# Expert stage: the first tile's normed rows copied to PSUM between its query steps, and all query steps of the other tiles inside the first tile's slots

## The diff under test

The early step 8 ahead of the slots is gone, and steps 8 to 15 start at slots 0, 11, 22, ... instead of steps 9 to 15 at slots 4, 16, 28, .... ScalarE's copy of the first tile's normed rows to PSUM stands after the scores of the first two steps, no longer after step 8. VectorE's dots of the first tile all read the PSUM copy, the first six too.

```diff
-EARLY = 1
-QUERY_FROM, QUERY_EVERY, HALF_AFTER = 4, 12, 4
+QUERY_EVERY, HALF_AFTER = 11, 4
...
 def late_step(s):
-    step, at = divmod(s - QUERY_FROM, QUERY_EVERY)
-    return (PH + EARLY + step, at) if 0 <= step < PH - EARLY else (None, None)
+    step, at = divmod(s, QUERY_EVERY)
+    return (PH + step, at) if step < PH else (None, None)
...
                 u, row = u_row(tile, s), xn[:, tile, :]
-                if tile in seated_in and s >= SEATED_AT:
+                if tile == FIRST or tile in seated_in and s >= SEATED_AT:
                     dve.wait_ge(seated, 2 * (tile + 1))
                     row = seated_in[tile][:, :]
...
             for n in range(Query.FIRST):
                 query.keep_scores(act, n)
+            act.wait_ge(gained, 1)
+            seat(FIRST)
             for n in range(Query.FIRST, PH):
                 query.copy_queries(act, n)
...
             query.keep_scores(act, PH - 1)
-            for n in range(PH, PH + EARLY):
-                query.copy_queries(act, n)
-                query.keep_scores(act, n)
-            act.wait_ge(gained, 1)
-            seat(FIRST)
             for s in range(SLOTS):
                 spread_slot(s)
...
             query.dots(pe, PH - 1)
-            for n in range(PH, PH + EARLY):
-                query.queries(pe, n)
-                query.dots(pe, n)
             seed(FIRST)
             for s in range(SLOTS):
                 mix(s)
```

## The program it belongs to

```python
def block(xb):
    tb = xb.shape[0]
    qh = (xb @ w_query).astype(jnp.float32).reshape(tb, PEER_HEADS, 2, PEER_HALF)
    scores = jnp.einsum('thpc,hpnc->thpn', qh, keys32)
    val, idx = lax.top_k(scores, PEER_TOPK)
    cand = (val[:, :, 0, :, None] + val[:, :, 1, None, :]).reshape(tb, PEER_HEADS, PEER_TOPK * PEER_TOPK)
    ...
    top_s, pos = lax.top_k(cand, PEER_TOPK)
    ids = jnp.take_along_axis(cand_id, pos, axis=-1).reshape(tb, PEER_HEADS * PEER_TOPK)
    gate = jax.nn.softmax(top_s, axis=-1).reshape(tb, PEER_HEADS * PEER_TOPK)
    u = u_emb[ids]
    act = jax.nn.gelu(jnp.einsum('ted,td->te', u, xb).astype(jnp.float32), approximate=False)
    w = (gate * act).astype(xb.dtype)
    return jnp.einsum('te,ted->td', w, v_emb[ids])
```

## Where the time went without the edit

| what | before |
|---|---|
| measured time, median of 3 | 3032.32 us |
| span of the profiled execution | 3143.4 us |
| TensorE busy (share of the span) | 2513.9 us (80%) |
| VectorE busy | 1811.6 us (58%) |
| ScalarE busy | 976.6 us (31%) |
| GpSimd busy | 1153.0 us (37%) |
| moved by DMA | 586.63 MB, mean 187 GB/s |
| first tile's slots, first dot | 1770 us |
| copy of the first tile's rows to PSUM starts | 1796.13 us |
| last one-tile scores kept by ScalarE | 1782.10 us, 0.38 us long |
| gain multiply of all four tiles ends (VectorE) | 1733.6 us |
| step 8: queries, dots on TensorE | 11.48 us, 1.90 us |
| 1810 to 2060 us: TensorE busy, DMA share | 0.92, 0.96 |

### One profiled run, no edit

How to read it: one execution, slowest core, us unless ns; L and a number is a source line. 1 busy time by engine, 2 the same in 40 slices (tenths; PEclk the granted TensorE clock), 3 DMA queues, 4 the chain that set the end, 5 groups by cost and what they waited for, 6 DMA issues and landing times. The chain is left out here.

```text
span 3143.4 us, 31729 instructions
## 1 busy us (share of the span) xinstructions
PE 2513.9 (80%) x10649; PEld 1759.3 (56%) x10649; DVE 1811.6 (58%) x3538; ACT 976.6 (31%) x2413; POOL 1153.0 (37%) x1001
## 2 busy tenths in 40 slices
PE   6998998898999888999998799976001337999995
PEld 5667888776867777986676544432001235444442
DVE  5664333543212841613562779887877779555555
ACT  4532333223122532423322233332003777111111
POOL 0003233432422123000002266655666643555554
PEclk9999998999998989899658899988555558999998
DMA  3221000222322012221002699998999875999998
GB/s 124 81 68 41 14 14 16 81 82 68 107 70 91 1 41 68 82 81 55 4 1 87 244 363 360 328 354 323 349 375 367 333 287 192 405 402 396 397 398 316
DMA packets 215791, 586.63 MB, mean 187 GB/s; under 512 B 21968, under 2 KB 75632, under 8 KB 215376
## 3 DMA queue, kind: packets, MB, share of 16 engines
q0 software_dynamic: 110592, 402.70, 34.1%
q1 hardware_dynamic: 105040, 181.94, 16.7%
HBM read 582.38 MB, written 2.20 MB: 186 GB/s over the span
## 5 line engine op out<-in xcount | busy, mean ns | idle before, releaser
L2902 POOL DMA_INDIRECT expert_weights<-in_peer_u,expert_ids x384 | 371.6, 968 | 207.2 <-issue 108.1
L3187 PE MATMUL ex_lone<-expert_weights,ex_diag 128*128 128x512 f32 x512 | 246.7, 636 | 65.1 <-ACT ex_diag L3059 47.2
L2962 DVE CUSTOM_DVE_ANT_0 expert_weights<-expert_weights,ex_lone 128x1024 f32<-128x1024 f32 x244 | 282.3, 1217 | 25.2 <-issue 25.2
L3217 PE MATMUL qu_qp<-weights_raw,expert_weights 128*128 128x512 f32 x512 | 244.9, 600 | 7.4 <-DMA weights_raw<-in_peer_v 6.3
L3217 PE MATMUL qu_sp<-weights_raw,expert_weights 128*128 128x512 f32 x512 | 240.6, 592 | 0.0
L3048 ACT ACTIVATE ex_small<-expert_dots 128x1 f32<-128x1 f32 x256 | 51.1, 200 | 558.8 <-DVE expert_dots L2962 496.2
L3187 PEld LDWEIGHTS ex_lone<-expert_weights,ex_diag 128*128 128x128 f32 x512 | 102.2, 204 | 198.7 <-issue 194.8
L2902 POOL DMA_INDIRECT expert_weights<-in_peer_v,expert_ids x128 | 125.6, 981 | 138.4 <-PE ex_lone L3187 74.0
L3217 PEld LDWEIGHTS qu_qp<-weights_raw,expert_weights 128*128 128x128 f32 x512 | 92.1, 189 | 142.8 <-issue 74.9
L3217 PEld LDWEIGHTS qu_sp<-weights_raw,expert_weights 128*128 128x128 f32 x512 | 97.3, 190 | 122.5 <-issue 122.5
L2962 DVE CUSTOM_DVE_ANT_0 expert_weights<-expert_weights,ex_build 128x1024 f32<-128x1024 f32 x122 | 142.0, 1217 | 32.0 <-ACT ex_build L3112 14.2
(11 more groups left out here) (541 smaller groups left out, 6642.0 us busy)
## 6 DMA issues: line engine op xcount, KB each, us to landing
weights_raw<-in_peer_v SPq DMA_DIRECT2D x128, 512.0 KB
weights_raw<-in_a_w_in SPq DMA_DIRECT2D x24, 1024.0 KB
weights_raw<-in_b_w_in SPq DMA_DIRECT2D x16, 1024.0 KB
weights_raw<-in_w_in SPq DMA_DIRECT2D x14, 1024.0 KB
weights_raw<-in_peer_query SPq DMA_DIRECT2D x11, 1024.0 KB
weights_raw<-in_a_w_out SPq DMA_DIRECT2D x8, 1024.0 KB
weights_raw<-in_b_w_out SPq DMA_DIRECT2D x8, 1024.0 KB
expert_weights<-in_peer_u,expert_ids POOLq DMA_INDIRECT x384
```

The lines of the kernel that those rows point to most:

```text
L2902: nc.gpsimd.indirect_dma_start(out=row, out_offset=None, in_=table, in_offset=bass.IndirectOffsetOnAxis(ap=ids[:, tile, s:s + 1], axis=0)) ...
L2962: nc.vector.tensor_tensor_reduce(u, u, row, 1.0, 0.0, ALU.mult, ALU.add, dot[:, tile % 2, s:s + 1]).then_inc(dotted, 1)
L3187: last = nc.tensor.matmul(acc[FIRST][half][:, :], diag[:, s % DIAGS, :], v_row(FIRST, s)[:, half * 512:(half + 1) * 512], start=False, sto ...
L3217: last = nc.tensor.matmul(acc[tile][half][:, :], w_t[:, k, b, :], v_block(b)[:, half * 512:(half + 1) * 512], start=False, stop=b == BLOCK ...
```

## Measured

The kernel after takes 3035.32 us (median of 20 runs, 3028.21 to 3044.83); the kernel before, run beside it, 3029.03 us (20 runs, 3021.83 to 3038.40).

The account below looks back on a forecast made before the run. The prediction took TensorE and DMA to limit by turns in the slots. From 3032.3 us it subtracted 8.1 us (14.8 gained in the opening less 6.7 given back), forecasting 3024.2 us, range 3015 to 3034.

Parts of the forecast that it names:

- The gain in the opening, put at 14.8 us: Opening of the expert stage: first weight starts at 1782.5 us, not 1797.26, so GpSimd resumes about 14.8 us earlier.
- The copy costs nothing between the first two query steps: ScalarE before 1740.26 us: the 1.11 us copy fits into 1.40 us of idle time, costing nothing.
- Half of the gain given back by 13.4 us more of TensorE in the slots (6.7 us): Slots: 13.4 us of queries and dots move in; TensorE and DMA limit by turns, so 6.7 us is lost.
- The chore that finds its scores kept only in its own slot: First chore for the other tiles: late scores and closer cadence may cost VectorE a few us more.
- worst case: Slots 0 to 87: TensorE limits throughout, late scores stall VectorE and gathers 5 to 6 us, 3037 us; slower given 0.08.
- What stands behind the first tile only shifts: Work after the first tile: moves in time only, with no gain or loss of its own.
- The prediction's base: Whole kernel before the change: 3032.3 us, from which the forecast subtracted its net gain.

## Review

### Why the prediction was wrong

The main cause of the 7.3 us: the change starts query step 9 at slot 11 instead of slot 4, so its scores are kept at slot 21, the very slot after which VectorE's first chore for tile 1 reads them. VectorE waits 5.86 us for them, TensorE then has no mixes for 4.74 us, GpSimd's gathers wait 3.85 and 4.48 us for the mixes, and the DMA share falls from 1.03 to 0.66 and 0.37, about 6.4 us of transfers lost in a stretch where the share is 1.03 before and after the hole. The first mixes after the gap are also slow, 0.91 us a matmul instead of 0.44, since the clock granted to TensorE was 0.50 after its 4.74 us idle. With that placement of steps 9 to 15 put alone into the kernel before, it took 3035.72 us (ratio 1.0020, 1.0008 to 1.0032); with the halves of a step three slots apart in the kernel after, so that the scores come at slot 18, it took 3028.87 us (0.9997, 0.9985 to 1.0009). The cause is thus shown both ways, with the one reservation that neither edit moves step 9 alone: the first moves steps 10 to 15 too, the second brings the halves of all eight steps closer. With that one chore run two slots later instead, VectorE still waited 4.29 us, the DMA share stayed at 0.97 or more and the kernel took 3031.92 us (1.0008, 0.9992 to 1.0024), in between and not settled by its interval.

**The gain in the opening, put at 14.8 us.** Wrong, and the largest error. The prediction took GpSimd's idle 24.7 us, VectorE's 14.18 us and DMA shares of 0.33 from one trace whose span was 3143.4 us, 111 us above the measured 3032.3, although both numbers stood in the same table. A second trace of the same kernel (span 3027.8) has 9.29 us for GpSimd and no wait of VectorE for the copied rows, and shares of 1.05 and 1.04 while GpSimd waits: the transfers did not stop in the opening, and a later dip is worth 1.3 us. Counted from the first query matmul, the change did let GpSimd go on 9.2 us sooner (49.4 us against 58.6), but that bought almost no transfers. With the copy moved early alone the kernel took 3026.61 us (0.9986, 0.9973 to 1.0000), about 4 us less and perhaps nothing.

**The copy costs nothing between the first two query steps.** Right. In the kernel after it runs at 1730.53 for 1.11 us and ScalarE still waits 0.39 us for the next product; the Trainium skill, "TensorE: Matmul & The Clock Gate", section "Architectural detail: the array is 16× 32×32, not 1× 128×128", has ScalarE's and VectorE's queues as strictly first in, first out, so that an instruction put there holds up what stands behind it; here it ended before the next one was due, as the trace shows.

**Half of the gain given back by 13.4 us more of TensorE in the slots (6.7 us).** Not borne out. The half came from a TensorE busy 0.92 and a DMA share of 0.96 from 1810 to 2060 us in the same 3143.4 us trace; in the second trace they are 0.94 and 1.01, so the transfers limit there. With all of step 8 in the slots and the scores in time the kernel took 3028.87 us, level with before (ratio 0.9997); a cost of 6.7 us would need an opening that wins over 7 us, and the transfers missing there were 1.3 us. Whether the moved step costs a microsecond or three is not resolved: 0.9997 for the kernel with it and 0.9986 with the copy alone have overlapping intervals.

**The chore that finds its scores kept only in its own slot.** Seen, but left out of the sum, and this is the step that turned the sign. The prediction gave it "a few us more", and in its worst case charged 5 to 6 us for it only together with a TensorE that limits everywhere. The wait measured 5.86 us, so that size was right, but its price did not need TensorE as the limit: it came out of the transfers, which have next to no slack in this stage (a mean share of 1.03 from 1765 to 1835 us and of 0.99 from 1865 to 2125) and whose issue hangs on the mixes. The Trainium skill, "DMA: Bandwidth & Descriptors", section "🔬 Anatomy of one DMA — SWDGE (gpsimd) path", says that DMA engines do not wait on semaphores, the wait being on the issuing sequencer; the trace agrees in that the share falls to 0.66 and 0.37 in the windows in which GpSimd stands idle 3.85 and 4.48 us for the mixes.

**What stands behind the first tile only shifts.** Right within what the traces can show: from the first query matmul the last first-tile dot comes 5.4 us later than before (412.0 against 406.6), and the end 5.9 us later (1308.9 against 1303.0).

The sum with the terms as measured: about 4 us or nothing won in the opening, and at slot 21 a loss of 6.1 us (1.0020, the placement of the steps alone) to 8.2 us (1.0024 - 0.9997, with and without the late scores in the kernel after), against 7.3 us measured in all. These are differences of ratios from separate sets of runs, each uncertain by some 4 us. The prediction's base, 3032.3 us from three runs, was besides 3.3 us above the 3029.03 us of twenty.

### What to carry to other kernels

Before a duration is taken from a trace, hold its span against the measured time; a trace 4% above the median may have its gaps stretched just where one wants to save. When work is moved to later slots, check its consumer's slot as well as its producer's load: a result that is due in the slot where it is made is a wait, and where the transfers run at their full share, any wait that reaches the engine that issues them can be time lost. Idle time of that issuing engine is worth little as long as what it issued before is still landing.

### What the runs showed of the hardware that was not expected

The same program was traced at spans of 3143.4 and 3027.8 us. In the long one two successive waits of ScalarE were 13.15 and 9.63 us instead of about 4, and slots 0 to 127 of the first tile took from 1770.2 to 2188.9 us, 419 us, against 365 us (1766.1 to 2131.4) in the other. The mean granted clock was 0.864 against 0.876, and nothing in the rows names what held the engines.

In the second trace of the kernel before, while GpSimd was idle for 9.29 us, the DMA share stayed at 1.04 to 1.05: the transfers already issued lasted at least that long. In the kernel after they ran short when two waits of 3.85 and 4.48 us came with only two gathers between them.

In the kernel after TensorE was idle for 4.74 us at slot 21, with a granted clock of 1.00 up to 1837 us, and then had 0.50, the 1.2 GHz level, from 1838 to 1840. Its mix matmuls took 0.91 us each there and 0.44 us each from 1845.73, so an idle gap cost about 1.9 us more than its own length.
